# First-half waits for held weights, feed-forward up units that wait for the gate product, and clears moved from VectorE to GpSimd

**Profile.** How to read it: one execution, slowest core, us unless ns; L and a number is a source line. 1 busy time by engine, 2 the same in 40 slices (tenths; PEclk the granted TensorE clock), 3 DMA queues, 4 the chain that set the end, 5 groups by cost and what they waited for, 6 DMA issues and landing times.

```text
span 2021.3 us, 32271 instructions
## 1 busy us (share of the span) xinstructions
PE 1950.9 (97%) x12571; PEld 1599.0 (79%) x12571; DVE 1253.6 (62%) x2079; ACT 855.3 (42%) x1426; POOL 176.3 (9%) x182
## 2 busy tenths in 40 slices
PE   9999999999999999999999998999999999988997
PEld 7766999787579988777777777888888787667996
DVE  6666887576578857444445577444445824867667
ACT  6442665354336655222322234222222433854442
POOL 2012000002010001000000005000000420302000
PEclk9999999999999999999999999999999999999999
DMA  9588665465977655232212223233332262636662
GB/s 254 167 320 290 188 188 207 136 190 198 344 234 193 199 188 176 78 101 64 83 62 89 78 63 125 85 103 92 94 104 86 81 156 95 91 88 199 186 187 83
DMA packets 328072, 300.49 MB, mean 149 GB/s; under 512 B 35142, under 2 KB 248466, under 8 KB 327968
## 3 DMA queue, kind: packets, MB, share of 16 engines
q1 hardware_dynamic: 322960, 283.22, 46.5%
q0 software_dynamic: 5008, 15.82, 2.3%
HBM read 297.85 MB, written 1.15 MB: 148 GB/s over the span
## 4 chain that ended last, share of the span: by engine, by line
PE 82%; DVE 8%; DMA 4%; ACT 2%; issue 1%; POOL 1%; SPq 1%; DVEq 0%; ACTq 0%; POOLq 0%
PE ps L447 24%; PE ps L449 24%; PE ps L448 24%; DVE w_lo L429 2%; PE ps L2101 2%; DMA raw<-in_ada_w 2%; DMA nb<-in_nat_rpb 2%; PE ps L598 1%; PE ps L2082 1%; ACT w_hi L422 1%; SPq L2495 1%; ACT xf L1802 1%; PE ps L492 1%; DMA raw<-in_w_in 0%; DVE small L1879 0%
## 5 line engine op out<-in xcount | busy, mean ns | idle before, releaser
L429 DVE TENSOR_TENSOR w_lo<-raw,w_hi 128x1024 fp32r<-128x1024 f32 x428 | 522.7, 1263 | 331.6 <-ACT w_hi L422 331.3
L422 ACT ACTIVATE w_hi<-raw 128x1024 fp32r<-128x1024 f32 x428 | 428.8, 1052 | 537.1 <-PE ps L447 452.5
L447 PE MATMUL ps<-zt_hi,w_hi 128*128 128x512 f32 (+1 forms) x816 | 276.4, 339 | 9.9 <-DVE hh_lo L2410 4.5
L448 PE MATMUL ps<-zt_lo,w_hi 128*128 128x512 f32 (+1 forms) x816 | 275.4, 338 | 0.0
L449 PE MATMUL ps<-zt_hi,w_lo 128*128 128x512 f32 (+1 forms) x816 | 275.2, 337 | 0.0
L447 PE MATMUL ps<-xt_hi,w_hi 128*128 128x256 f32 x864 | 239.1, 277 | 1.9 <-DVE w_lo L429 1.8
L449 PE MATMUL ps<-xt_hi,w_lo 128*128 128x256 f32 x864 | 238.6, 276 | 0.0
L448 PE MATMUL ps<-xt_lo,w_hi 128*128 128x256 f32 x864 | 238.6, 276 | 0.0
L447 PEld LDWEIGHTS ps<-zt_hi,w_hi 128*128 128x128 f32 x816 | 154.3, 189 | 30.3 <-issue 6.7
L449 PEld LDWEIGHTS ps<-zt_hi,w_lo 128*128 128x128 f32 x816 | 155.3, 190 | 18.3
L448 PEld LDWEIGHTS ps<-zt_lo,w_hi 128*128 128x128 f32 x816 | 154.5, 189 | 18.2
(11 more groups left out here) (392 smaller groups left out, 3328.0 us busy)
## 6 DMA issues: line engine op xcount, KB each, us to landing
raw<-in_mlp_w SPq DMA_DIRECT2D x128, 512.0 KB, 4.5
raw<-in_ada_w SPq DMA_DIRECT2D x96, 512.0 KB, 7.2
raw<-in_w_up SPq DMA_DIRECT2D x88, 512.0 KB, 5.2
raw<-in_w_in SPq DMA_DIRECT2D x56, 512.0 KB, 4.9
raw<-in_ret_w_in SPq DMA_DIRECT2D x48, 512.0 KB, 4.3
raw<-in_w_down SPq DMA_DIRECT2D x44, 512.0 KB, 4.1
raw<-in_nat_w_in SPq DMA_DIRECT2D x24, 512.0 KB, 5.1
raw<-in_w_out SPq DMA_DIRECT2D x16, 512.0 KB, 7.4
```

What stands on the lines that cost most here:

```text
L422: nc.scalar.activation(w_hi[:, t, w], raw[:, s, w], ACT.Copy).then_inc(on("w_hi"), act.gives("w_hi"))
L429: nc.vector.tensor_tensor(w_lo[:, t, w], raw[:, s, w], w_hi[:, t, w].bitcast(F32), ALU.subtract).then_inc(on("w_split"), dve.gives("w_split"))
L447: first = nc.tensor.matmul(out_ap, l_hi, r_hi, start=start, stop=False)
L448: nc.tensor.matmul(out_ap, l_hi, r_lo, start=False, stop=False)
```

**Timings so far.**

| | before |
|---|---|
| time, median of 3 runs | 2028.79 us (2020.75 to 2042.35) |
| profiled execution, span | 2021.3 us |
| TensorE (PE) busy | 1950.9 us (97%) |
| VectorE (DVE) busy | 1253.6 us (62%) |
| ScalarE (ACT) busy | 855.3 us (42%) |
| GpSimd (POOL) busy | 176.3 us (9%) |
| TensorE, 1245 to 1255 us: busy, granted clock | 6.63 of 10 us, 0.83 |
| TensorE, 1255 to 1270 us: busy, granted clock | 15.00 of 15 us, 1.00 |

**Computes.**

```python
def hybrid_layer(x, ...):                       # first block, two of these
    q_a, k_a, v_a, a_logit, b_logit, z, q_b, k_b, v_b = jnp.split(x @ w_in, offs, -1)
    mix = jnp.concatenate([gdn_mixer(q_a, ...), moba_mixer(q_b, k_b, v_b, pos)], -1) @ w_out
    x = layer_norm(DEEPNORM_ALPHA * x + mix, ln1_g, ln1_b)
    gate, val = jnp.split(causal_dwconv(x @ w_up, ffn_conv_w) + ffn_conv_b, 2, -1)
    return layer_norm(DEEPNORM_ALPHA * x + (jax.nn.silu(gate) * val) @ w_down, ln2_g, ln2_b)

def sq_relu_mlp(h, w1, w2):
    return jnp.square(jax.nn.relu(h @ w1)) @ w2

for i in range(DEPTH):                          # second block; the mixer is retention, then neighbourhood
    h, hc = x * (1.0 + sc1) + sh1, ctx * (1.0 + sc1c) + sh1c
    y, yc = mixer(h, hc, ...)                   # retention: ((q k^T * decay) v, normed, * silu(g)) @ w_o
    x = layer_norm_2(DN_ALPHA * x + g1 * y, ln_g[i, 0], ln_b[i, 0])
    x = layer_norm_2(DN_ALPHA * x + g2 * sq_relu_mlp(x * (1.0 + sc2) + sh2, w1, w2), ln_g[i, 1], ln_b[i, 1])
    if not last:
        ...                                     # the same two steps for ctx
```

**Patch.** The helpers that hold a unit (`out_held`, `down_by_tile`, `down_held`, `rows_by_tile`, `up_by_stream`, and the units of `pe_down_norm4`, of `pe_first_qk` and of the gate in `pe_head`) wait for one half first, and for the second where the first user reaches it. In the feed-forward an up unit waits for `hm`, the product that read its PSUM banks, and no longer for `hh`; in the first chunk it waits for neither. Every pair of down units now waits for `hh`. A retention head releases its last slot without a wait for `y_add`; that wait stands before the next head's up units. GpSimd clears each tile of `y` right after it has used it, but not behind the first layer's feed-forward (`m == 1`), and VectorE waits for `zeroed`. The parts left out do the same in the other helpers that hold a unit, and rename the semaphore of another clear.

```diff
...
@@ -530,9 +530,11 @@
                 x = slice(t * P, (t + 1) * P)
                 for c in range(2):
                     if t == 0:
-                        held[c] = unit_slot(pe)
+                        held[c] = unit_slot(pe, 1)
                     hi, lo = held[c]
                     for k in range(4):
+                        if t == 0 and k == 2:
+                            second_half(pe)
                         w = slice(512 * k, 512 * k + 512)
                         first, last = three(out(c, t), x_hi[:, k0 + k, x], x_lo[:, k0 + k, x], hi[:, w], lo[:, w],
                                             False, k == 3)
...
@@ -979,7 +985,7 @@
         def pool_start(pool):
             G.memset(rows[:, :, :], 0.0).then_inc(on("p_step"), pool.gives("p_step"))
             G.memset(rows2[:, :, :], 0.0).then_inc(on("p_step"), pool.gives("p_step"))
-            G.memset(cs[:, :, :], 0.0).then_inc(on("cs_zero"), pool.gives("cs_zero"))
+            G.memset(cs[:, :, :], 0.0).then_inc(on("zeroed"), pool.gives("zeroed"))
             G.memset(lay[:, :], 0.0).then_inc(on("p_step"), pool.gives("p_step"))
             pool.eng.wait_ge(on("p_step"), pool.given("p_step"))
 
...
@@ -1899,13 +1905,15 @@
 
             hi, lo = {}, {}
 
-            def product(c, t, unit_ends=False):
+            def product(c, t, unit_ends=False, first_of_unit=False):
                 if c == 0 and ready:
                     pe.eng.wait_ge(on(ready), pe.takes(ready))
                 if c == 1 and y_banks:
                     pe.eng.wait_ge(on("y_add"), pe.beyond("y_add", t + 1))
                 x = slice(t * P, (t + 1) * P)
                 for k in range(4):
+                    if first_of_unit and k == 2:
+                        second_half(pe)
                     w = slice(512 * k, 512 * k + 512)
                     first, last = three(ps[4 * c + t][:, :], h_hi_[:, k, x], h_lo_[:, k, x], hi[c][:, w], lo[c][:, w],
                                         k == 0, k == 3)
@@ -1917,11 +1925,11 @@
                 pe.eng.wait_ge(on("zn"), pe.takes("zn"))
                 pe_turned(pe, y[:, t, :], (t, 4 + t), ends_unit)
 
-            hi[0], lo[0] = unit_slot(pe)
-            product(0, 0, True)
+            hi[0], lo[0] = unit_slot(pe, 1)
+            product(0, 0, True, True)
             product(0, 1)
-            hi[1], lo[1] = unit_slot(pe)
-            product(1, 0)
+            hi[1], lo[1] = unit_slot(pe, 1)
+            product(1, 0, False, True)
             product(1, 1)
             product(0, 2)
             product(0, 3)
...
@@ -1988,6 +1996,8 @@
                 pool.eng.wait_ge(on("p_step"), pool.given("p_step"))
                 G.tensor_tensor(x_of(t), x_of(t), gn2[:, 1, :], ALU.add).then_inc(
                     on("zs_new"), pool.gives("zs_new"))
+                if clears_y:
+                    G.memset(y[:, t, :], 0.0).then_inc(on("zeroed"), pool.gives("zeroed"))
 
         def down_unit(pe, h_hi_, h_lo_, tiles, banks, ready=None):
             hi, lo = unit_slot(pe, 1)
@@ -2072,6 +2083,7 @@
                 pe_first_qk(pe)
             else:
                 for n in range(2):
+                    pe.eng.wait_ge(on("y_add"), pe.beyond("y_add", 2 * n + 2))
                     up_unit(pe, [ps[2 * n][:, :], ps[2 * n + 1][:, :]], zt_hi, zt_lo, "proj_ps")
             for j in range(2):
                 rows_product(pe, [[ps[4 + t][:, :]] for t in ALL], zt_hi, zt_lo, range(4 * j, 4 * j + 4),
@@ -2101,10 +2113,12 @@
                     ins = T.matmul(ps[4 + t][:, :], s_, rv[:, v, :], start=n == 0, stop=n == len(keys) - 1)
                 ins.then_inc(on("pv_ps"), pe.gives("pv_ps"))
             rows_product(pe, [[ps[t][:, :]] for t in ALL], zt_hi, zt_lo, range(4), True, False, None)
-            hi, lo = unit_slot(pe)
+            hi, lo = unit_slot(pe, 1)
             for t in ALL:
                 x = slice(t * P, (t + 1) * P)
                 for k in range(4):
+                    if t == 0 and k == 2:
+                        second_half(pe)
                     w = slice(512 * k, 512 * k + 512)
                     first, last = three(ps[t][:, :], zt_hi[:, 4 + k, x], zt_lo[:, 4 + k, x], hi[:, w], lo[:, w],
                                         False, k == 3)
@@ -2122,7 +2136,6 @@
             else:
                 down_unit(pe, rt_hi, rt_lo, ALL, ALL, ready="rt")
                 down_unit(pe, rt_hi, rt_lo, ALL, ALL)
-                pe.eng.wait_ge(on("y_add"), pe.beyond("y_add", 4))
                 release(pe)
 
         def act_ret(act):
@@ -2326,18 +2339,22 @@
             tok = slice(tiles[0] * P, 2 * SEQ)
             n_tok = len(tiles) * P
 
-            def up(j):
-                pe.eng.wait_ge(on("hh"), pe.takes("hh", 2))
+            pe.takes("hh", 4)
+
+            def up(j, banks_read=True):
+                if banks_read:
+                    pe.eng.wait_ge(on("hm"), pe.takes("hm", 2))
                 up_unit(pe, [ps[2 * j][:, 0:n_tok], ps[2 * j + 1][:, 0:n_tok]], zt_hi, zt_lo, "up_ps", (tok, tok))
 
             def up_by_stream():
 
-                pe.eng.wait_ge(on("hh"), pe.takes("hh", 2))
-                hi, lo = unit_slot(pe)
+                hi, lo = unit_slot(pe, 1)
                 for n in range(2):
                     x = slice(n * SEQ, (n + 1) * SEQ)
                     pe.eng.wait_ge(on("zT"), pe.takes("zT", NT))
                     for f in range(2):
+                        if n == 0 and f == 1:
+                            second_half(pe)
                         for k in range(KT):
                             c = f * 1024 + k * P
                             first, last = three(ps[f][:, x], hi[:, c:c + P], lo[:, c:c + P], zt_hi[:, k, x],
@@ -2346,6 +2363,9 @@
                                 begun(pe, first)
                 last.then_inc(on("up_ps"), pe.gives("up_ps"))
 
+            def first_chunk(c):
+                return pe.loop is None and c == 0
+
             def step(what, b, c):
                 if len(tiles) == 4 and c is last_down:
                     pe.eng.wait_ge(on("hh"), pe.takes("hh", 4))
@@ -2353,19 +2373,20 @@
                     return
                 for j in range(2):
                     if what == "up":
-                        if j == 0 and pe.loop is None and c == 0:
+                        if j == 0 and first_chunk(c):
                             if len(tiles) == 4:
                                 up_by_stream()
                             else:
-                                up(j)
+                                up(j, False)
                         else:
-                            up(j)
+                            up(j, not first_chunk(c))
                     else:
-                        if j == 0 and c is last_down:
+                        if j == 0:
                             pe.eng.wait_ge(on("hh"), pe.takes("hh", 4))
                         down_unit(pe, hh_hi[:, b, :, :], hh_lo[:, b, :, :], tiles, down_banks(j, tiles))
 
             mlp_program(pe, f"mlp{len(tiles)}", step)
+            pe.takes("hm", 4)
 
         def act_mlp(act, tiles):
             streams = sorted({stream_of(t) for t in tiles})
@@ -2420,9 +2441,7 @@
                             dve_ahead(dve, 0, tiles)
                 if what == "up" and dve.loop is None and c == 0:
                     dve.eng.wait_ge(on("zs_new"), dve.takes("zs_new", len(tiles)))
-                    for t in tiles:
-                        V.memset(y[:, t, :], 0.0).then_inc(on("v_step"), dve.gives("v_step"))
-                    dve.eng.wait_ge(on("v_step"), dve.given("v_step"))
+                    dve.eng.wait_ge(on("zeroed"), dve.takes("zeroed", len(tiles)))
 
             mlp_program(dve, f"mlp{len(tiles)}", step)
             dve.eng.wait_ge(on("y_add"), dve.given("y_add"))
...
```

More of the change, by code:

```diff
@@ L157 @@
     "tensor.mlp4": {"made w_used": 8, "made up_ps": 4, "made dn_ps": 16, "used w_split": 16, "used y_add": 16,
-        "used hh": 8},
+        "used hh": 8, "used hm": 8},
     "tensor.mlp2": {"made w_used": 8, "made up_ps": 4, "made dn_ps": 8, "used w_split": 16, "used y_add": 8,
-        "used hh": 8},
+        "used hh": 8, "used hm": 8},
 }
@@ L549, in down_by_tile @@
                 for j in range(2):
+                    if t == 0 and j == 1:
+                        second_half(pe)
                     for c in range(2):
@@ L565, in down_held @@
                         pe.eng.wait_ge(on("h"), pe.takes("h", 2))
-                        held[n] = unit_slot(pe)
+                        held[n] = unit_slot(pe, 1)
                     hi, lo = held[n]
@@ L1107, in act_params2 @@
             act.eng.wait_ge(on("par2"), act.given("par2"))
-            act.eng.wait_ge(on("cs_zero"), act.takes("cs_zero"))
+            act.eng.wait_ge(on("zeroed"), act.takes("zeroed"))
             A.activation(cs[:, :, 22:24], par2[:, 0, 64:80].rearrange("p (n k) -> p k n", n=2), ACT.Silu).then_inc(
@@ L1979, in pool_gains2, with pool_stream @@
```

(7 more changed lines are left out.)

**Forecast.** TensorE was taken to bound the kernel, so only its waits could shrink: 5 + 6 + 2 + 1 = 14 us, less some 3 us reappearing, about 11 us, 0.5%. Predicted 2017 us, range 2006 to 2030 us.

**Outcome.** The kernel now needs 1.1% less time.

| | before | after |
|---|---|---|
| time, median (runs, lowest to highest) | 2026.78 us (4, 2020.75 to 2042.35) | 2003.55 us (4, 2001.45 to 2007.9) |
| ratio to before, 95% interval | | 0.9885 (0.9857 to 0.9913) |
| profiled execution, span | 2021.3 us | 2003.4 us |

The account below looks back on a forecast made before the run.

Parts of the forecast that it names:

- What bounds the kernel: Whole kernel: TensorE is busy for 1951 of 2021 us, so the change can only win from the 70 us it stands.
- Held units: Units waiting for both halves of the split weight: five or six each give back up to 1.2 us, about 5 us.
- The feed-forward's wait: Start of the four-tile feed-forward: the 4.5 us wait for the low part goes, plus about 1.5 us of clock: 6 us.
- The clears: Clears move from VectorE to GpSimd: little cost in the four-tile stage, about 1 us perhaps won in the last stage.
- the danger that they would slow VectorE's splits further: GpSimd's clears prolong slow splits, next splits come late, two feed-forwards lose some 8 us each, ending near 2040 us.
- The release of the retention heads: Retention heads: releasing the slot before the last sums drops 2.3 us of waiting, counted as 2 in the sum.
- The 3 us taken off for waits that would reappear: TensorE's waits: some 3 us of the 14 us gain reappear as waits for the next split.
- The scatter of the runs: Whole kernel: the times of before lie 20 us apart, more than the predicted gain.

**Why the prediction was wrong.**

The changed kernel took 2003.55 us instead of 2026.78. The main cause is that TensorE, which bounds the kernel, stopped standing at places where it had waited for more than it needed; the largest single one is the start of the four-tile feed-forward. By stretches of the trace (means of three traces of before and two of the changed kernel) 7.0 us came from there, 4.5 from four held units, 4.1 from the retention heads, 3.6 from the held unit behind the norm and 1.9 from the start of the last feed-forward: 21 us of the 23 that were timed, within that measurement's interval of 18 to 29 us.

The forecast added up 5 us for the held units, 6 for the feed-forward's wait, 2 for the retention heads and 1 for the clears, and took 3 off: 11 us. The stretches gave 8.1, 7.0, 4.1 and 1.9 us, with nothing to take off. The mechanism was right; two terms, each 3 us off, failed most: the held units, and what was taken off.

**What bounds the kernel: right.** The prediction had TensorE busy for 1951 of 2021 us and let only its waits count. After, it was busy for 1947.7 of 2003.4 us with the same matmuls.

**Held units, about 5 us predicted: right in mechanism, 3 us short by the clock.** Six units had stood for the split, as predicted. Each of four gave back 1.13 us, one half's split, 4.5 us together. A fifth, behind the norm between the four-tile feed-forward and the neighbourhood layer, gave back 3.6 us: 1.1 for the half split and 2.4 on average because the stand there was followed by half clock (matmuls 0.43 us apart instead of 0.23) in four of five traces that had it, and in none of six in which the unit waited for one half. With the half waits alone the kernel took 0.9968 of its time (0.9947 to 0.9989), and that stretch was already as short as in the whole change. The sixth, ahead of the retention heads, gave back next to nothing, for TensorE then stood 0.5 us for the low part of its input.

**The feed-forward's wait, 6 us predicted: right in size, not the only way there.** With the new feed-forward waits alone the stretch lost 6.35 us, of which the row of the wait had shown 4.5 as standing, and its granted clock stayed at 1.00 instead of 0.83; the kernel took 0.9958 of its time (0.9933 to 0.9983). But with only the clears moved it lost 3.7 us too, and with the wait put back into the changed kernel only 3.0 us came back. Wait and clears overlap here: the new waits take all of the stand, the clears alone more than half of the stretch's loss.

**The clears, 1 us predicted, and the danger that they would slow VectorE's splits further: it came once and cost nothing.** A clear took GpSimd 0.96 us, and beside it VectorE was not held up: of the two low parts of the hidden values the one beside the clear took 0.68 us, the one beside a tensor operation 2.88, together 3.49 us instead of 5.60. The Trainium skill says, on the page SBUF — State Buffer in the section Who interferes with whom, that a VectorE instruction with two inputs in SBUF contends with a GpSimd instruction that reads SBUF and not with one that only writes it. This trace agrees: 2.88 against 0.68 us for the same instruction. The next two splits, still beside GpSimd's stream, took 4.06 us where they had taken 2.36 behind it, and TensorE didn't wait for them. In the last feed-forward the clears are worth 1.3 to 1.6 us: put back on VectorE, that stretch took 43.12 us instead of 41.5 to 41.8, with a wait of 1.7 us for a split in it that the changed kernel doesn't have.

**The release of the retention heads, 2.3 us predicted: mis-sized, it was 4.1.** The prediction took the idle time of the matmuls, 0.8 us for each of three heads. The weight load ahead of the matmul stood 1.2 us, 3.6 in all, and the units behind the three releases and those right after them gave back 3.7; the other 0.4 is a slower pace of matmuls in one head, and no gain: the changed kernel has it too in one of its two traces, in the first head, ahead of the stretch. With that wait put back alone the heads took 4.8 us longer than in the changed kernel, 0.8 of it such a pace. The feed-forward's wait reads alike: 4.5 us at the matmul, 5.0 at its weight load, and with the new waits there alone that unit came 5.1 us sooner. The Trainium skill says, on the page Perfetto Trace Analysis in the section Identifying the Most-Contended Engine, that the busy share of matmuls is not a good measure of how close TensorE is to its roofline, because pipelined instructions look smaller in the trace. That rule is on busy time, and no run here tests it; for a wait, this trace shows the weight load as the better measure.

**The 3 us taken off for waits that would reappear: wrong.** It rested on no row. The wait for the split fell from 10.3 to 2.0 us, the two other waits vanished, and no wait for a later split took their place. What did appear is 1.1 us, two waits for the low part of a unit's own input; they lie at the sixth held unit and at the start of the four-tile feed-forward, whose stretch is 7.0 us shorter even so. Without the 3 us, and with the heads, the low clock behind the norm and the feed-forward starts at their measured size, the sum would have been 21 us, or 2008 us from the 2028.79 that it started from.

**The scatter of the runs was put in the range as if it ran both ways.** It does, in places that the change doesn't touch (below), but a part of it belonged to the waits themselves: the kernel before carried half clock of varying length behind two of its stands, and the changed kernel, in its two traces, has none there.

What stays open: the change timed a second time gave 0.9873 (0.9853 to 0.9894), 21.5 to 30 us, so that up to some microseconds more than the 21 located may be real. The traces can't show where they would lie: outside the five stretches those of the changed kernel are 4 us longer, not shorter, within a scatter of 12 us over all eleven. Nor does a run show why a stand at one place is followed by half clock in one execution and not in the next.

**What to carry to other kernels.**

Where one engine is busy nearly all the time, list its waits, look for each at whether it waits for more than the next instruction reads, and price it at the weight load rather than at the matmul, with the low clock that follows it in the trace. Don't take off a share for waits that may reappear unless a row shows the next thing that would be late. Compare stretches between two marks in several traces of each kernel: whole spans of one kernel differed here by 6 us, the stretch of the retention heads by 0.04.

**What the runs showed of the hardware.**

The granted clock behind a stand differed with the stand. At the start of the four-tile feed-forward it was 0.66 to 0.83 over ten microseconds in the four traces with a stand of 3.1 to 4.8 us, and 1.00 in the two with 2.5. Behind the norm a stand of 1.2 us was followed by half clock in four of five traces, though in all five TensorE had been busy for 7.6 of the ten microseconds ahead of it. These are too few places for a rule.

The pace of the 256-column matmuls in a loop has two levels, and the same kernel shows either. The last feed-forward's loop took 133.99 us in the first trace of the kernel before and 131.46 in the other two; the changed kernel had 131.46 twice, and with only the clears put back 133.99. Timeline of TensorE in that loop, the first and then the second trace of the kernel before:

```profile
1886.62 0.28 PE L447 MATMUL ps<-zt_hi,w_hi 128*128 128x256 f32 x1
...
1886.98 0.28 PE L447 MATMUL ps<-zt_hi,w_hi 128*128 128x256 f32 x1
```

```profile
1884.47 0.28 PE L447 MATMUL ps<-zt_hi,w_hi 128*128 128x256 f32 x1
...
1884.81 0.28 PE L447 MATMUL ps<-zt_hi,w_hi 128*128 128x256 f32 x1
```

Three matmuls take 0.36 us in one and 0.34 in the other, with no wait between them and the granted clock at 1.00. An up loop of the first block, too, was 5.6 us longer in two of the other traces (the changed kernel's second, and before with the feed-forward's waits alone), and the second layer's 5.0 us longer in a third (the changed kernel with the feed-forward's wait back). The 512-column matmuls have a slower pace as well: one unit of a retention head took 11.20 us instead of 11.00, in the second or third head in all seven traces with the old wait at the release, and in the first in three of the four without it. What chooses the level no run here shows.
